# Second pass of a two-pass expert gather: the columns of expert_v are packed round the DMA engines by 0/1 matrices

## The chip, the cores and the metric

The kernel runs on all 8 cores of one Trainium2 chip. Each core computes 32 of the 256 tokens on its own; the cores exchange nothing. The metric is the device time of one execution, in microseconds (us), taken on the slowest core; lower is better. Each core has TensorE (PE), VectorE (DVE), ScalarE (ACT), GpSimd (POOL), the sync engine (SP) that issues the weight loads, and 16 DMA engines that all transfers share.

## What is computed

One layer of a streaming encoder: two gated mixers side by side (mLSTM and sliding-window attention), then a channel mixer (PEER) that picks experts for each token. All that the change touches lies in the last part:

```python
def peer(x, w_q, sub_keys, expert_u, expert_v):
    q = (xt @ w_q).reshape(T, P_HEADS, 2, P_HALF)          # 8 heads
    s = jnp.einsum('thcd,ckd->thck', q, sub_keys)
    v1, i1 = lax.top_k(s[:, :, 0], P_TOPK)                 # top 16 of 128, twice
    v2, i2 = lax.top_k(s[:, :, 1], P_TOPK)
    cand = (v1[..., :, None] + v2[..., None, :]).reshape(T, P_HEADS, P_TOPK * P_TOPK)
    best, pos = lax.top_k(cand, P_TOPK)                    # 16 experts a head
    e_idx = i1[pos // P_TOPK] * P_KEYS + i2[pos % P_TOPK]  # of 16384
    g = jax.nn.softmax(best, axis=-1)
    act = gelu(einsum('thkd,td->thk', expert_u[e_idx], x))
    return einsum('thk,thkd->td', g * act, expert_v[e_idx])
```

A row of expert_u or expert_v is 2048 float32, 8 KB. A core needs 32 tokens x 8 heads x 16 = 4096 rows of each.

## The kernel before, in words

The weights of the layer come in 164 loads of 1 MB that SP issues. After them the experts are done in two passes of 4 heads each. A pass has 128 rows (4 heads x 32 tokens, one per partition) and 16 columns, the 16 choices. One indirect DMA of POOL gathers one column: up to 128 rows of 8 KB, one into each partition. There are 13 buffers of 1 MB (`gather_buf`), used in turn by 68 gathers in the order of `gather_kind`: 16 of u and 16 of v for the first pass ("u", 0 and "v", 0), 2 of listed u rows ("list u"), 16 of u for the second pass, 8 of v, 2 of listed v rows, 8 of v. An index past the table makes the DMA leave that row out.

First pass. Every u row is fetched; DVE multiplies each column by the token (`dot(0, k)`) and sums it. Rows of v that several (token, head) pairs chose are fetched once: DVE compares names (`later_copies`), ACT counts (`counted`), DVE and PE find which copy fetches (`choose`, `place`, `keep`), and PE adds the weights of all copies (`merge`, `turn_merged`), which ACT spreads into matmul weights (`merged_out` and `spread` in `spread_out`). PE then multiplies each v column into the output (`values`).

Second pass. DVE does the routing (`routing(1)`), counts each expert by two one-hot tables (`hot`, PE's `table`, `count_up`) and writes a list of up to 256 experts that were chosen at least twice (`write_list`, semaphore `listed`). These are fetched once, in two columns. `find_listed` marks the entries that are on the list; their rows are left out of the 16 u columns and the 16 v columns. For the listed u rows PE turns them round and multiplies by the tokens (`list_products`), splits and looks them up (`split_products`, `look`, `add_looked`); for v it adds the weights to the list (`list_merge`). The v columns of either pass are stored with column k turned by 8k partitions (`rotated(ident_twice, k)`), by matmuls with a shifted identity (`place`, `place_all` for the indices; `turn_weights` for the weights).

The order of the work on each engine is written out by hand, as the last lines of each engine's function; an engine runs its list in order and waits on semaphores. POOL issues a gather when its indices are there and when the buffer, last used 13 gathers earlier, is free: v column j of the second pass waits for the dot of u column j + 3 (columns 0 to 7), the listed v columns for the dots of 11 and 12, v columns 8 to 10 for those of 13 to 15.

## Time and profile before

| | us |
|---|---|
| median of 3 runs (lowest, highest) | 713.45 (712.27, 715.63) |
| profiled execution, its own time | 716.17 |
| its span, core 3 (the slowest) | 714.4 |
| spans of the other cores, 0 to 7 without 3 | 709.3, 702.4, 714.1, 702.8, 708.1, 706.0, 712.3 |
| busy on core 3: PE, DVE, ACT, POOL | 591.0, 593.9, 450.0, 121.1 |
| DMA of core 3 | 232.21 MB, mean 325 GB/s |
| of it the gathers' queue | 9968 packets, 57.26 MB |

The span runs from the first to the last instruction of a core; what the profiled execution takes beyond it, 1.7 us, lies around the program. A timeline row is one instruction, or several alike in a row, with its start and its time in us, its engine, its line in the kernel before, the tile that it writes and those that it reads; in brackets stands how long its engine idled before it and who released it. In the names, `raw`, `gx`, `n`, `x` and `heads_buf` are gather buffers, `same` and `hot_a`/`hot_b` hold masks, `PS` is PSUM. A matmul in float32 is recorded as two.

### The profile page before, as it was taken

To read this page: it belongs to the slowest core of one execution; us is meant where nothing else is said; L and a number is where in the kernel's file an instruction comes from. 1 tells how busy PE (TensorE), PEld (TensorE's weight loads), DVE (VectorE), ACT (ScalarE), POOL (GpSimd) and SP (SyncE) were. 2 spreads that over 40 slices of the span, in tenths; PEclk is the share of its full clock that TensorE was granted. 3 is DMA by queue.
4 is the path that set the end of the run, shared out by engine and by line. 5 is a ranking of instruction groups with operands and counts; after the bars stand their busy time and mean duration, and the time that the engine had idled before them with its cause. 6 is when DMAs were issued, how large, how long until landed. Compare 5 with 4: busy or idle time off the path is not lost.

```text
span 714.4 us, 8602 instructions; the slowest of 8 cores (702.4 to 714.4 us)
## 1 busy us (share of the span) xinstructions
PE 591.0 (83%) x2916; PEld 413.3 (58%) x2916; DVE 593.9 (83%) x892; ACT 450.0 (63%) x621; POOL 121.1 (17%) x95
## 2 busy tenths in 40 slices
PE   2799999999979999999986998999849347498375
PEld 2667788888857766668964545433425333268331
DVE  4899787787798899989987988889889999857970
ACT  3787967766786788988976877777736841033000
POOL 1000000010010000000010000000046567166670
PEclk9999888888886999999997998999969657598578
DMA  8999999999999999999999999999999999799996
GB/s 279 343 300 342 344 347 327 312 290 301 328 294 304 310 336 340 333 347 326 349 334 350 335 339 336 344 347 337 340 340 339 345 338 327 251 316 339 332 327 231
DMA packets 34219, 232.21 MB, mean 325 GB/s; under 512 B 5757, under 2 KB 5773, under 8 KB 5973
## 3 DMA queue, kind: packets, MB, share of 16 engines
q1 hardware_dynamic: 24048, 174.34, 73.3%
q0 software_dynamic: 9968, 57.26, 23.8%
q8 instruction: 23, 0.38, 0.3%
q14 instruction: 20, 0.16, 0.1%
q10 hardware_dynamic: 160, 0.07, 0.1%
HBM read 245.97 MB, written 0.26 MB: 345 GB/s over the span
## 4 chain that ended last, share of the span: by engine, by line
PE 45%; DVE 23%; DMA 16%; issue 7%; ACT 6%; POOL 1%; POOLq 0%; DVEq 0%; SPq 0%; ACTq 0%
DMA raw<-in_units 12%; DVE wlo L1322 9%; PE PS L859 7%; PE PS L860 6%; PE PS L914 4%; PE PS L869 3%; PE PS L870 3%; PE PS L854 3%; PE PS L855 3%; PE PS L856 3%; ACT whi L535 3%; DMA gx<-in_expert_v,vidx 2%; DVE raw L1678 2%; PE PS L1045 2%; ACT same L807 2%
## 5 line engine op out<-in xcount | busy, mean ns | idle before, releaser
L1322 DVE TENSOR_TENSOR wlo<-raw,whi 128x1024 fp32r<-128x1024 f32 x328 | 387.2, 1225 | 47.2 <-PE PS L856 19.7
L535 ACT ACTIVATE whi<-raw 128x1024 fp32r<-128x1024 f32 x328 | 335.5, 1053 | 106.7 <-PE PS L856 32.4
L859 PE MATMUL PS<-whi,xt 128*128 128x512 f32 x288 | 128.1, 445 | 9.5 <-DVE wlo L1322 9.5
L860 PE MATMUL PS<-wlo,xt 128*128 128x512 f32 x288 | 121.6, 422 | 0.0
L859 PEld LDWEIGHTS PS<-whi,xt 128*128 128x128 f32 x288 | 60.4, 210 | 27.8 <-DVE wlo L1322 10.1
L860 PEld LDWEIGHTS PS<-wlo,xt 128*128 128x128 f32 x288 | 60.5, 210 | 9.7
L869 PE MATMUL PS<-whi,heads_t 128*64 128x512 f32 x128 | 57.5, 449 | 5.8 <-DVE wlo L1322 5.8
L870 PE MATMUL PS<-wlo,heads_t 128*64 128x512 f32 x128 | 53.7, 420 | 0.0
L914 PEld LDWEIGHTS PS<-const,ev 128*128 128x128 f32 (+1 forms) x272 | 37.6, 207 | 21.1 <-ACT ev L630 11.7
L914 PE MATMUL PS<-const,ev 64*128 64x32 f32 (+2 forms) x272 | 38.6, 287 | 12.0 <-ACT ev L630 8.7
L1678 DVE SCALAR_TENSOR_TENSOR raw<-raw,xw 128x2048 f32<-128x2048 f32 x17 | 38.4, 2289 | 5.1 <-DMA raw<-in_expert_u,eidx 4.7
L456 POOL TENSOR_TENSOR kt<-kt,sig 128x1024 f32<-128x1024 f32 x2 | 6.7, 3352 | 202.6 <-ACT sig L612 202.6
L869 PE MATMUL PS<-whi,xw_t 128*64 128x512 f32 x64 | 27.6, 432 | 12.5 <-DVE wlo L1322 12.0
L854 PE MATMUL PS<-whi,xt 128*128 128x512 f32 x80 | 34.8, 435 | 1.2 <-DVE wlo L1322 1.2
L856 PE MATMUL PS<-whi,xt 128*128 128x512 f32 x80 | 34.0, 425 | 0.0
L855 PE MATMUL PS<-wlo,xt 128*128 128x512 f32 x80 | 34.0, 425 | 0.0
L865 PE MATMUL PS<-whi,px 128*64 128x256 f32 x128 | 32.2, 291 | 0.1
L866 PE MATMUL PS<-wlo,px 128*64 128x256 f32 x128 | 31.7, 287 | 0.0
L869 PEld LDWEIGHTS PS<-whi,heads_t 128*64 128x64 f32 x128 | 18.6, 145 | 21.5 <-issue 12.0
L869 PE MATMUL PS<-whi,y_t 128*64 128x512 f32 x64 | 27.0, 422 | 2.4 <-DVE wlo L1322 2.3
L870 PE MATMUL PS<-wlo,xw_t 128*64 128x512 f32 x64 | 26.4, 413 | 0.0
L870 PE MATMUL PS<-wlo,y_t 128*64 128x512 f32 x64 | 26.0, 407 | 0.0
(374 smaller groups left out, 899.3 us busy)
## 6 DMA issues: line engine op xcount, KB each, us to landing
raw<-in_units SPq DMA_DIRECT2D x164, 1024.0 KB, 10.6
xs<-in_x_seq SPq DMA_DIRECT2D x2, 1024.0 KB, 7.9
raw<-in_expert_u,eidx POOLq DMA_INDIRECT x17
x<-in_x_own POOLq DMA_DIRECT2D x1, 256.0 KB, 7.6
out<-ev SPq DMA_DIRECT2D x1, 256.0 KB, 2.1
raw<-in_expert_v,vidx POOLq DMA_INDIRECT x14
gx<-in_expert_u,eidx POOLq DMA_INDIRECT x9
gx<-in_expert_v,vidx POOLq DMA_INDIRECT x9
```

The source lines that it names most:

```text
L535: act.activation(whi[:, u % HI, :], raw[:, n % RAW, (u % 2) * HW:(u % 2 + 1) * HW], ACT.Copy).then_inc(hi_made, 1)
L854: pe.matmul(o, xh, vh, start=first, stop=False)
L855: pe.matmul(o, xh, vl, start=False, stop=False)
L856: mm = pe.matmul(o, xl, vh, start=False, stop=last)
L859: pe.matmul(PS[:, b % 2, :], x, vh, start=first, stop=False)
L860: mm = pe.matmul(PS[:, b % 2, :], x, vl, start=False, stop=last)
L865: pe.matmul(o, x, vh[:, at], start=first and j == 0, stop=False)
L869: pe.matmul(PS[0:2 * OWN, b % 2, :], x, vh, start=first, stop=False)
L870: mm = pe.matmul(PS[0:2 * OWN, b % 2, :], x, vl, start=False, stop=last)
L914: mm = pe.matmul(fold_at(b)[:, i * w:(i + 1) * w], src[:, i * P:(i + 1) * P], f, start=True, stop=True)
L1322: dve.tensor_tensor(wlo[:, u % LO, :], raw[:, n % RAW, (u % 2) * HW:(u % 2 + 1) * HW], whi[:, u % HI, :].bitcast(F32), ALU.subtract).then_ ...
L1678: dve.scalar_tensor_tensor(rows, rows, 1.0, xw[:], ALU.mult, ALU.mult, accum_out=act_u[:, a, k:k + 1]).then_inc(dot_done, 1)
```

## The change

- A second-pass v column is no longer turned by 8k partitions but packed. DVE and PE sum, for each group of 8 partitions (`MEMBERS`), the rows of the first pass's v columns and of the second pass's u columns (`add_load`, `loads`), order the 16 groups by that number (`rank_rows`, `load_row`, `number_places`) and give every partition a place 1 to 128, one partition of each group in turn, the least loaded group first (`place_row`). For each column, DVE writes a 128x128 matrix of 0 and 1 in float32 (`move_rows`, 16 of them, `moved`) that sends the column's r-th row to place r. These matrices replace the shifted identities in `place_all` and `turn_weights`. The factor `alone` in `weights(1, h)` goes, since the matrix has no 1 for a listed entry.
- Two dots of the first pass, columns 4 and 9 (`PE_DOTS`), move from DVE to PE and ACT (`turn_own`, `turned_out`, `own_products`); DVE only takes the diagonal (`own_dot`).
- Order. DVE: the second pass's experts are worked out 16 at once; `weights(0, 1)` comes behind `write_list`; `find_listed` goes by quarters, each of which releases 4 u gathers; in the dots of the second pass `keep_all` and `split_products` stand behind dot 4 and `mask_lists` behind dot 5 (before: `mask_lists` and `keep_all` behind dot 1, `split_products` behind dot 5). PE: `values(0, 2)` before `merge(0, 3)`; the packing's sums before `values(0, 3)`; `list_products`, `place_all`, `name_columns(1)` in this order, where it was the names, the placing, the products. ACT: the turned listed rows are copied out ahead of the second pass's names.

DVE around the count of experts, before:

```order
L1663 TENSOR_SCALAR gate<-bv 128x16
L1742 TENSOR_TENSOR hot_a<-hk,h_t 128x2048
L1742 TENSOR_TENSOR hot_b<-hk,h_t 128x2048
L1688 SCALAR_TENSOR_TENSOR gate<-gate,gsum,act_g 128x8
L1696 CAST piece<-gate 128x8
L1698 TENSOR_TENSOR rest<-gate,piece 128x8
L1696 CAST piece<-rest 128x8
L1698 TENSOR_TENSOR rest<-rest,piece 128x8
L1696 CAST piece<-rest 128x8
L1702 TENSOR_TENSOR parts<-piece,const 128x768
L1748 TENSOR_SCALAR sq_t<-PS 128x128
```

and now:

```order
L1768 TENSOR_SCALAR gate<-bv 128x16
L1854 TENSOR_TENSOR hot_a<-hk,h_t 128x2048
L1854 TENSOR_TENSOR hot_b<-hk,h_t 128x2048
L1860 TENSOR_SCALAR sq_t<-PS 128x128
L1861 SCALAR_TENSOR_TENSOR sq_t<-const,sq_t 128x128
L1863 CAST h_t<-sq_t 128x128
L1865 COPY h_t<-PS 128x1
```

What stood between the one-hot tables and the count (L1688 to L1702, the weights of the first pass's second half) is gone from there and stands behind the list.

DVE between the marking of listed entries and the dots of the second pass, before:

```order
L1779 TENSOR_SCALAR hot_b,lists_sb<-h_t,name 128x256 x8
L1782 SCALAR_TENSOR_TENSOR eidx<-lists_sb,name 128x8
L1784 TENSOR_SCALAR choice<-lists_sb 128x8
L1785 TENSOR_SCALAR lists_sb<-lists_sb 128x8
L1786 SCALAR_TENSOR_TENSOR choice<-lists_sb,name 128x8
L1678 SCALAR_TENSOR_TENSOR raw,act_u<-raw,xw 128x2048 x2
L1794 TENSOR_SCALAR same<-names,h_t 128x2048 x2
L1800 CAST vidx<-PS 128x16
L1678 SCALAR_TENSOR_TENSOR raw,act_u<-raw,xw 128x2048 x2
```

and now:

```order
L1905 SCALAR_TENSOR_TENSOR load<-numbers,load_sb 128x1
L1911 TENSOR_TENSOR row_rank<-PS,lists_sb 128x16
L1912 SCALAR_TENSOR_TENSOR place_of<-PS,numbers 128x1
L1913 TENSOR_SCALAR load_sb<-PS 128x1
L1914 COPY load_sb<-PS 128x1
L1919 TENSOR_SCALAR sq_t,place_of<-PS,load_sb 128x16
L1922 TENSOR_TENSOR place_of<-place_of 128x1
L1929 TENSOR_SCALAR same<-PS,row_rank 128x128 x8
L1929 TENSOR_SCALAR merged_t<-PS,row_rank 128x128 x8
L1783 SCALAR_TENSOR_TENSOR raw,act_u<-raw,xw 128x2048 x4
L1783 SCALAR_TENSOR_TENSOR x,act_u<-x,xw 128x2048
L1943 TENSOR_SCALAR vidx<-PS 128x16
```

L1678 before and L1783 now is the dot. Ahead of the first dot stand now the packing's sums (L1904 to L1922) and the 16 matrices (L1929); the indices of v (`vidx`) are now taken behind five dots, with the names' masks (L1794 before) later still.

PE from the end of the first pass's weights to the listed products, before:

```order
L1149 MATMUL PS<-const,merged_t 128x32 x8
L1249 MATMUL PS<-raw,spread 32x512 x4
L1249 MATMUL PS<-x,spread 32x512 x4
L1249 MATMUL PS<-gx,spread 32x512 x12
L1249 MATMUL PS<-n,spread 32x512 x4
L1249 MATMUL PS<-heads_buf,spread 32x512 x4
L1249 MATMUL PS<-raw,spread 32x512 x4
L1117 MATMUL PS<-const,name 128x128 x16
L1191 MATMUL PS<-choice,ident_twice 128x2 x16
L1203 MATMUL PS<-const,raw 128x128 x32
L1211 MATMUL PS<-xw_t,same 128x64 x32
```

and now (L1220 to L1297 of the new file are the packing's sums, the four last v columns of the first pass, and the turning):

```order
L1243 MATMUL PS<-lists_sb,upto 128x16
L1248 MATMUL PS<-const,load_sb 128x16
L1254 MATMUL PS<-const,place_of 128x128
L1343 MATMUL PS<-gx,spread 32x512 x4
L1343 MATMUL PS<-n,spread 32x512 x4
L1343 MATMUL PS<-heads_buf,spread 32x512 x4
L1343 MATMUL PS<-raw,spread 32x512 x4
L1297 MATMUL PS<-const,raw 128x128 x32
L1305 MATMUL PS<-xw_t,same 128x64 x32
L1260 MATMUL PS<-choice,same 128x2 x8
L1260 MATMUL PS<-choice,merged_t 128x2 x8
L1167 MATMUL PS<-const,name 128x128 x16
```

L1117 before and L1167 now are the names, L1191 and L1260 the placing, L1203 and L1297 the turning of the listed rows, L1211 and L1305 their products.

The diff, cut to its core:

```diff
+PLACE_AT, TURNS, MEMBERS = 64, P // OWN, P // 16
+PE_DOTS = (4, 9)
 MASK_AT = [P * (TOP * k - k * (k - 1) // 2) for k in range(TOP + 1)]
 
 
@@ -225,6 +227,12 @@
...
+        moved = [same[:, MASK_AT[TOP] - 2 * 8 * P:MASK_AT[TOP]].bitcast(F32).rearrange("p (k c) -> p k c", k=8),
+                 merged_t[:, 8 * P:].rearrange("p (k c) -> p k c", k=8)]
...
+            def turned_out(i):
+
+                if i:
+                    act.wait_ge(lookup_mm, i)
+                for q in range(4):
+                    act.wait_ge(u_turned_mm, 4 * i + q + 1)
+                    act.activation(half_turned[q // 2][:, q % 2 * BLK:(q % 2 + 1) * BLK], PS[:, 4 + q, :], ACT.Copy
+                                   ).then_inc(u_turned_sb, 1)
+
...
+            def loads():
+
+                pe.wait_ge(load_set, 1)
+                for g in range(TURNS):
+                    pe.matmul(PS[:, 3, 0:2], members_twice[:, 0], load[:, g, :], start=(g == 0), stop=False)
+                pe.matmul(PS[:, 3, 0:2], members_twice[:, 0], load[:, TURNS, :], start=False, stop=True)
+                pe.matmul(PS[:, 3, PLACE_AT:PLACE_AT + TOP], upto[:, 0, :], alone, start=True, stop=True).then_inc(load_mm, 1)
+
+            def load_row():
+
+                pe.wait_ge(load_set, 2)
+                pe.matmul(PS[:, 3, PLACE_AT:PLACE_AT + P // MEMBERS], load_sb[:, 0:1].to_broadcast([P, P]),
+                          ident.rearrange("p (g s) -> p g s", s=MEMBERS)[:, :, 0], start=True, stop=True).then_inc(load_mm, 1)
+
+            def place_row():
+
+                pe.wait_ge(load_set, 3)
+                pe.matmul(PS[:, 3, P:2 * P], place_of[:, 0:1].to_broadcast([P, P]), ident, start=True, stop=True).then_inc(load_mm, 1)
+
             def place_all():
 
-                pe.wait_ge(flagged, 4)
+                pe.wait_ge(moved_set, TOP)
                 for k in range(TOP):
-                    mm = pe.matmul(PS[:, 1, 2 * k:2 * k + 2], rotated(ident_twice, k), choice[:, 1, k, :], start=True, stop=True)
+                    mm = pe.matmul(PS[:, 1, 2 * k:2 * k + 2], moved[k // 8][:, k % 8, :], choice[:, 1, k, :], start=True, stop=True)
                 mm.then_inc(placed_all, 1)
 
...
+            def turn_own(i):
+
+                k = PE_DOTS[i]
+                pe.wait_ge(*landed("u", 0, k))
+                if i == 0:
+                    pe.wait_ge(names_sb, 4)
+                for q in range(4):
+                    if i:
+                        pe.wait_ge(u_turned_sb, 4 * (i - 1) + q + 1)
+                    for j in range(4):
+                        mm = pe.transpose(PS[:, 4 + q, j * P:(j + 1) * P], gather_buf[k][:, (4 * q + j) * P:(4 * q + j + 1) * P], ident)
+                    mm.then_inc(u_turned_mm, 1)
+
+            def own_products(i):
+
+                if i:
+                    pe.wait_ge(dot_done, PE_DOTS[i - 1] + 1)
+                for kc in range(KC):
+                    if kc % 4 == 0:
+                        pe.wait_ge(u_turned_sb, 4 * i + kc // 4 + 1)
+                    mm = pe.matmul(PS[:, 3, i * 2 * OWN:(i + 1) * 2 * OWN], half_turned[kc // 8][:, kc % 8 * P:(kc % 8 + 1) * P],
+                                   xw_t[:, kc, :].bitcast(F32), start=(kc == 0), stop=(kc == KC - 1))
+                mm.then_inc(lookup_mm, 1)
+
             def list_products():
 
-                pe.wait_ge(names_sb, 8)
+                pe.wait_ge(spread_done, TOP)
+                pe.wait_ge(moved_set, TOP)
...
+            own_products(0)
+            turn_own(1)
             pe.wait_ge(list_set, 1)
             place(0, 0)
+            own_products(1)
             place(0, 1)
             merge(0, 0)
             merge(0, 1)
@@ -1280,14 +1378,17 @@
             row_of_each()
             list_out()
             merge(0, 2)
+            turn_merged(0, 2)
+            values(0, 2)
             merge(0, 3)
-            turn_merged(0, 2)
             turn_merged(0, 3)
-            values(0, 2)
+            loads()
+            load_row()
+            place_row()
             values(0, 3)
+            list_products()
+            place_all()
             name_columns(1)
-            place_all()
-            list_products()
             look()
             list_merge(0)
             turn_weights(0)
...
+            def add_load():
+
+                dve.wait_ge(upto_set, 8)
+                dve.tensor_reduce(load_sb[:, 0:1], last[:, 0, :], AX.X, ALU.add)
+                dve.tensor_copy(load[:, TURNS, 1:2], numbers[:, 0:1])
+                step(dve.tensor_scalar(alone, listed_slot, -1.0, 1.0, ALU.mult, ALU.add))
+                dve.tensor_reduce(load[:, 0:TURNS, 0], alone.rearrange("p (g k) -> p g k", g=TURNS), AX.X, ALU.add)
+                dve.scalar_tensor_tensor(load[:, TURNS, 0:1], numbers[:, 0:1], 1.0 / 1024, load_sb[:, 0:1], ALU.mult, ALU.add
+                                         ).then_inc(load_set, 1)
+
+            def rank_rows():
+
+                dve.wait_ge(load_mm, 1)
+                dve.tensor_tensor(row_rank[:], PS[:, 3, PLACE_AT:PLACE_AT + TOP], alone, ALU.mult)
+                dve.scalar_tensor_tensor(place_of[:, 0:1], PS[:, 3, 1:2], -2.0, numbers[:, 1:2], ALU.mult, ALU.add)
+                dve.tensor_scalar(load_sb[:, 1:2], PS[:, 3, 0:1], -1.0 / 32, None, ALU.add)
+                dve.tensor_copy(load_sb[:, 0:1], PS[:, 3, 0:1]).then_inc(load_set, 1)
+
+            def number_places():
+
+                dve.wait_ge(load_mm, 2)
+                step(dve.tensor_scalar(often[:, 0:P // MEMBERS],
+                                       PS[:, 3, PLACE_AT:PLACE_AT + P // MEMBERS], load_sb[:, 1:2],
+                                       None, ALU.is_lt, ALU.add, accum_out=place_of[:, 1:2]))
+                dve.tensor_tensor(place_of[:, 0:1], place_of[:, 0:1], place_of[:, 1:2], ALU.add).then_inc(load_set, 1)
+
+            def move_rows():
+
+                dve.wait_ge(load_mm, 3)
+                dve.wait_ge(merge_turned, 4)
+                for k in range(TOP):
+                    dve.tensor_scalar(moved[k // 8][:, k % 8, :], PS[:, 3, P:2 * P], row_rank[:, k:k + 1], None, ALU.is_equal
+                                      ).then_inc(moved_set, 1)
 
             def mask_lists():
 
...
                 dve.tensor_tensor(list_spread, of[:, :, 2], list_spread, ALU.add).then_inc(weights_set, 1)
 
             for k in range(TOP):
-                dot(0, k)
+                if k in PE_DOTS:
+                    own_dot(PE_DOTS.index(k))
+                else:
+                    dot(0, k)
                 if k == 3:
                     dve.wait_ge(list_mm, 1)
                     dve.tensor_copy(place_col, PS[:, 1, 0:2 * LISTS].rearrange("p (n c) -> p n c", c=2)[:, :, 0]
                                     ).then_inc(list_set, 1)
-                if k in (5, 6, 9, 10):
-                    choose(0, (5, 6, 9, 10).index(k))
-                if k in (6, 7, 10, 11):
-                    keep(0, (6, 7, 10, 11).index(k))
-                if k == 7:
+                if k in (6, 7, 11, 12):
+                    choose(0, (6, 7, 11, 12).index(k))
+                if k == 8:
                     weights(0, 0)
-                if k in (3, 7):
-                    for j in range(2 * k - 6, 2 * k + 2):
+                if k in (3, 6):
+                    for j in range(0 if k == 3 else 8, 8 if k == 3 else TOP):
                         later_copies(0, j)
+                if k in (6, 9, 12, 13):
+                    keep(0, (6, 9, 12, 13).index(k))
             routing(1)
             hot()
-            weights(0, 1)
             count_up()
             write_list()
-            find_listed(0)
-            find_listed(1)
+            weights(0, 1)
+            for g in range(4):
+                find_listed(g)
+            add_load()
+            rank_rows()
+            number_places()
+            move_rows()
             for k in range(TOP):
                 dot(1, k)
-                if k == 1:
+                if k == 4:
+                    keep_all()
+                    split_products()
+                if k == 5:
                     mask_lists()
-                    keep_all()
-                if k == 5:
-                    split_products()
                 if k == 8:
                     add_looked(0)
                 if k == 9:
```

## Rows read from the trace of the kernel before

**Rows 1.** Core 3, stretches; after the engines: granted clock, DMA share, GB/s.

```profile
610.00:620.00 10.00, 2.88 (x20) 2.26 (x20) 8.71 (x21) 0.00 (x0) 0.00 (x0) 0.50 0.92 325
...
620.00:630.00 10.00, 9.19 (x48) 6.40 (x48) 8.38 (x48) 1.79 (x6) 4.64 (x5) 0.80 0.61 210
...
640.00:650.00 10.00, 10.00 (x79) 10.00 (x77) 6.20 (x8) 5.55 (x12) 5.12 (x5) 0.83 1.00 346
...
700.00:710.00 10.00, 6.03 (x52) 0.99 (x41) 0.00 (x0) 0.00 (x0) 0.00 (x0) 1.00 0.75 275
```

**Rows 2.** POOL, core 3: start us, us, line, operation, [idle before <-releaser].

```profile
527.10 1.07 POOL L507 DMA_INDIRECT gx<-in_expert_u,eidx  x1 [27.50 <-DVE eidx L1641]
...
621.55 1.00 POOL L513 DMA_INDIRECT raw<-in_expert_u,h_t  x1 [16.26 <-DVE h_t L1770]
...
675.75 2.28 POOL L513 DMA_INDIRECT raw<-in_expert_v,vidx  x1 [3.97 <-DVE raw L1678]
```

**Rows 3.** DVE, core 3, first pass and second routing, same columns.

```profile
564.09 2.28 DVE L1678 SCALAR_TENSOR_TENSOR heads_buf<-heads_buf,xw 128x2048 f32<-128x2048 f32 x1
...
599.27 0.08 DVE L1678 DVE_READ_ACCUMULATOR gx<-gx,xw 128x1 f32 x1
...
603.81 0.18 DVE L1628 TENSOR_SCALAR ba<-bi 128x8 uint32<-128x8 uint32 x1
...
605.99 0.08 DVE L1621 MATCH_VALUE_LOAD cand<-bv,cand 128x8 f32 x1
...
616.36 0.28 DVE L1748 TENSOR_SCALAR sq_t<-PS 128x128 f32<-128x128 f32 x1
...
620.60 0.16 DVE L1770 TENSOR_SCALAR h_t<-h_t 128x2 uint32<-128x2 f32 x1
```

**Rows 4.** DVE, core 2, second routing.

```profile
596.69 0.48 DVE L1612 MAX8 tv<-sc 128x8 f32<-128x128 f32 x2
```

**Rows 5.** DVE, core 3, second pass.

```profile
622.53 0.48 DVE L1779 TENSOR_SCALAR_CACHE_REDUCE hot_a<-h_t,name 128x256 bf16<-128x256 f32 x1
...
634.59 2.36 DVE L1678 SCALAR_TENSOR_TENSOR raw<-raw,xw 128x2048 f32<-128x2048 f32 x1 [4.73 <-DMA raw<-in_expert_u,eidx]
...
645.30 2.28 DVE L1678 SCALAR_TENSOR_TENSOR raw<-raw,xw 128x2048 f32<-128x2048 f32 x1
...
656.85 0.22 DVE L1806 COPY ev<-PS 128x64 f32<-128x64 f32 x1 [2.62 <-PE PS L1211]
...
662.96 2.29 DVE L1678 SCALAR_TENSOR_TENSOR n<-n,xw 128x2048 f32<-128x2048 f32 x1
...
683.73 2.29 DVE L1678 SCALAR_TENSOR_TENSOR raw<-raw,xw 128x2048 f32<-128x2048 f32 x1
```

**Rows 6.** PE, core 3, same columns.

```profile
557.66 1.06 PE L1264 MATMUL PS<-x,const 32*32 32x512 f32 x8
...
614.33 1.89 PE L1164 MATMUL PS<-hot_b,hot_a 128*128 128x128 bf16 x16 [10.68 <-DVE hot_b L1742]
...
621.82 6.67 PE L1140 MATMUL PS<-same,parts 128*96 128x512 bf16 x28
...
637.19 3.84 PE L1117 MATMUL PS<-const,name 128*128 128x128 f32 x32
...
640.87 3.63 PE L1191 MATMUL PS<-choice,ident_twice 128*128 128x2 f32 x32
...
644.36 5.36 PE L1203 MATMUL PS<-const,raw 128*128 128x128 f32 x32
...
649.55 7.26 PE L1211 MATMUL PS<-xw_t,same 128*128 128x64 f32 x64
...
695.48 3.64 PE L1249 MATMUL PS<-raw,ev 128*32 128x512 f32 x16
...
698.89 2.88 PE L1249 MATMUL PS<-raw,spread 128*32 128x512 f32 x24
...
710.15 1.07 PE L1249 MATMUL PS<-gx,spread 128*32 128x512 f32 x8 [0.64 <-DMA gx<-in_expert_v,vidx]
```

127 lines of the change are left out of this document (83 added, 44 removed).

## The prediction

> **What bounds the kernel now.** I read the cores first, then core 3, the slowest, by stretches, then its POOL, DVE and PE in order of time. The stretches say that the last part is one stream of gathers: where it runs undisturbed, in 640 to 650, the core moves 346 GB/s. The reader is to see where it does not: the DMA engines are busy 0.92 of 610 to 620, 0.61 of 620 to 630 and 0.75 of 700 to 710 [rows 1]. The first hole is 0.8 + 3.9 = 4.7 us, the tail 2.5 us. The hole has a name in POOL's rows: the first listed gather waited 16.26 us for DVE's list, and was issued at 621.55 [rows 2]. DVE did not idle on the way there: dots up to 599.27, then the routing, the tables, the list at 620.76 [rows 3]. The tail is the time in which some engines have emptied their share and others have not. PE takes the last column at 710.15, and 3.2 us behind its end (711.22) the span ends [rows 6].
>
> But the engines have more than one thing in front of them. A v column of the second pass is issued only when a dot has freed its buffer: POOL waited 3.97 us for one at 675.75 [rows 2]. And behind the last dot (683.73 + 2.21 = 685.94, rows 5) DVE and PE have work that no DMA shortens: they reach the listed v columns at 695.48, 9.5 us later; those take 3.64, and the eight last v columns cost 0.96 each (24 records in 2.88) [rows 6]. That is 9.54 + 3.64 + 7.7 = 20.9 us of pure work behind the last dot, which would end at 706.8, only 4.4 us before PE's real end. This slack is the most that a better stream can give while the last dot stays where it is.
>
> **The change part by part.** All sums are in core 3's span.
>
> *To the list.* Two dots of 2.2 us go (the rows' 2.28 less the overlap with the next), two diagonals of 0.3 come (a DVE operation of 128x64 out of PSUM took 0.22, and an accumulator's read 0.08) [rows 3, 5]. PE is free at 557.66 + 1.06 = 558.7, at the full clock, since those 8 records took what 8 took at 710.15 in a stretch at 1.00 [rows 1, 6]. Half of the turning of listed rows is at most 2.7 and half of their products 3.6 [rows 6]: the first diagonal can start at 565.0, and DVE reaches it at 564.1. So 0.9 of wait: -4.4 + 0.6 + 0.9 = -2.9. Bounds: -3.8 with no wait, and about +2 if PE ran at half clock there and ACT's four more copies each time held up the counts that `choose` waits for; I take the near end. The experts at once: the stretch 603.81 to 605.99 goes [rows 3], and the remaining one gets wider by at most 0.7: -1.5. Moving `weights(0, 1)` from between tables and count gives nothing: PE's table ran from 614.33 for 1.89, and the count began at 616.36 [rows 3, 6]; the weights stood in its shadow. Sum: the list 4.4 us sooner, at 616.3, and the hole nearly closed. POOL's new constants cost nothing: they stand ahead of the first gather, before which POOL idled 27.50 us [rows 2]; without that cover they would delay it by the time of some six short instructions.
>
> *From the list to the first dot.* Before, DVE had marked everything at 634.59 - 4.73 = 629.86 and then waited for data until 634.59 [rows 5]. Now: weights 2.2 (618.5), marking 8.0 (0.40 for each of 16, from 622.53 on, and the small steps; 626.5), sums 0.9 (627.4). Then it waits for PE. PE may start `merge(0, 2)` at 618.5: 12 of the 28 merges that took 6.67, the first at low clock, so 3.6 (622.1); ACT's copy, the turning and the first spread 2.0; four v columns at 1.07 (628.5); `merge(0, 3)` 3.4, copy and turning 1.5 (633.4); the sums 12 records at 0.11 as in L1191 (634.8) [rows 6]. Three answers between DVE and PE at 0.5 to 0.7 each: 636.6. The 16 matrices: nearest is a compare of 128x128 out of PSUM in 0.28 (L1748, rows 3), some 0.21 in a row of them; with 256 columns and a sum it was 0.47 [rows 5]. So 3.4, at most 7.5; I take 3.7. First dot at 640.3, against 634.59: 5.7 us later, though its data come earlier.
>
> *From the first dot to the last.* Before, DVE waited in this part too: dot 2 came only at 645.30, the split only at 656.85 [rows 5]. So the late start is made good: five dots end at 651.4. Now it waits for the places. PE has the four last v columns done at 640.9 and starts the listed products, 12.5 us before (644.36 to 656.85), of which part ran below full clock; bounds 10.8 and 14.5, I take 11.6 (652.5). Placing 3.6 (656.1). DVE idles 4.7. Split 1.7, dot 5 2.2, masks by 662.0 (names 3.84 on PE and a copy), dots 6 to 8: 668.6, against 662.96 + 2.21 = 665.17 before [rows 5, 6]. From there on it is the same work less 0.2 for `alone`: the last dot ends 3.3 us later, at 689.2. Bounds: as before (0), and 10 later with the dearest matrices and products.
>
> *The gathers.* The list runs 4.4 ahead, but v column 7 waits for dot 10, which is 3.3 late: issue at 679 instead of 675.75. The queue in front of the engines covers it. The packed columns give back of the 2.5 us of tail most, so the last landing comes near 706.
>
> *The end.* 689.2 + 20.9 - 0.2 (the second half's factor) = 709.9, against 711.22: **-1.3 us**. The gain of the DMA engines is there, but DVE and PE take the bound. The profiled execution took 716.17 (1.7 around its span), which would become 714.9. The median of the runs shown is 2.7 below it, so the forecast is 713.45 - 1.3 = **712.1**. Other cores do not take over: their DVE and PE work is the same, and core 2, the next, begins its second routing at 596.69, 2.6 us before core 3 [rows 3, 4].
>
> **Rivals.** (a) *The gain comes through.* The products run at full clock, the matrices at 0.21, the exchanges are short, and the last dot ends where it did. Then 685.7 + 20.7 = 706.4, -4.8: 708.6. For it: much PE time before stood at full clock. Against it: the order puts placing and names behind the products, and DVE has only five dots to fill 15 us.
>
> (b) *The groups of 8 partitions are not what one DMA engine serves*: slower. The gathers' queue moved 57.26 MB, 6990 rows; without the 16 full columns that is 95 rows a gather, 5.9 an engine. Packed, they lie in the first six partitions of each eight. If an engine served two runs of four partitions, one engine would get 8 rows where its neighbour gets 4, in each of 16 columns: 2.1 rows above the mean, 16 times, at 8192 B / (346/16 GB/s) = 0.379 us: 12.7 us [rows 1]. The last column would land 12.7 - 4.4 = 8.3 us later, PE's end likewise, and the time would be 713.45 + 8.3 = 721.8. No row shows which partitions an engine serves; against it stands only that an unpacked column is indifferent to it. The Trainium skill, DMA: Bandwidth & Descriptors, section The descriptor swizzle, states this very grouping for a 128-partition transfer (engine 0 writes partitions 0 to 3 and 32 to 35); by that page the time would be 721.8, by groups of eight 712.1. It is stated for a plain 1 MiB transfer, these are indirect ones, and no run here shows it yet.
>
> (c) *The packing is dear.* Matrices at 0.47 and products at 14.5 us: +3.8 + 2.9 on the last dot, 689.2 + 6.7 + 20.7 = 716.6, +5.4: 718.8; with half of it 715.5. For it: PE falls to a clock of 0.50 to 0.80 in stretches with gaps [rows 1], and now it waits for 16 matrices between its parts. From 1.3 us of extra lateness on it eats the gain.
>
> **How the numbers follow.** The forecast 0.53 (710 to 715), (a) 0.22 (707 to 710), (b) 0.08, (c) 0.17 (715 to 719). A measurement of this kernel tells 0.5%, 3.6 us, from no change: faster means below 709.9, slower above 717.0. Faster: (a) and 0.03 at the forecast's edge, 0.25. Slower: (b) and 0.10 of (c), 0.18. The same: 0.57. Range 707.5 to 717.5, which leaves out a few hundredths of (a), (b) and the upper half of (c).
>
> **What would show it.** Right: POOL's first listed issue near 617; DMA share above 0.9 in 620 to 630; first dot near 640; one DVE wait of 4 to 5 us for PE's placing ahead of `vidx`; last dot near 689; the last v columns on PE back to back, hardly waiting for DMA; the tail of the DMA share steep. Wrong: dots that wait for nothing at 651 and end by 686 (a); a DMA tail of 10 us at half the engines (b); matrices over 5 us or the products over 13 (c). The forecast also falls if the first diagonal waits for several us, as the list then does not move.

## The result, and the profile after

The changed kernel takes **722.36 us** (median of 4 runs, 721.53 to 723.02) where before takes 714.52 in the same session (4 runs, 712.27 to 715.63): a ratio of **1.0122 [1.0097, 1.0147]**, slower. The prediction, 712.1 us and "the same", was wrong. On another chip the ratio was 1.0171 [1.0142, 1.0199], so one pair of kernels differs by half a per cent from chip to chip.

Which core is slowest differs from run to run. In the profile of before it was core 3, which issued its first u gather at 527.10 us [rows 2]. After the change the same core issues it at 517.02 and still ends later, with a span of 718.5 us. The late start of before goes with a lower clock and not with the kernel: the same core ran at a granted clock of 0.81 in 100 to 250 us where it has 0.98 after the change, and its DMA engines moved 310 GB/s there instead of 339 (first before, then after):

```profile
100.00:250.00 150.00, 143.71 (x591) 116.54 (x590) 121.61 (x141) 107.66 (x130) 6.71 (x2) 0.81 0.99 310
...
100.00:250.00 150.00, 140.31 (x640) 107.62 (x640) 135.66 (x165) 114.95 (x151) 6.36 (x2) 0.98 1.00 339
```

So the two profiles are compared here from marks in each core, and the runs by the mean of the eight cores' spans.

Core 3 after the change, by stretches (to be read against [rows 1]; the last three numbers of a row are the granted clock, the busy share of the DMA engines, and GB/s):

```profile
core 3: us, PE busy (x) PEld busy (x) DVE busy (x) ACT busy (x) POOL busy (x), PEclk, DMA share, GB/s
610.00:620.00 10.00, 8.88 (x42) 3.81 (x44) 4.93 (x28) 1.41 (x5) 4.78 (x5) 0.53 0.98 322
620.00:630.00 10.00, 8.26 (x50) 5.81 (x43) 0.77 (x7) 1.41 (x5) 2.17 (x3) 0.81 0.93 313
630.00:640.00 10.00, 10.00 (x78) 6.08 (x78) 9.90 (x21) 4.22 (x9) 6.14 (x4) 0.85 0.39 108
650.00:660.00 10.00, 7.96 (x40) 7.76 (x40) 5.15 (x13) 3.67 (x5) 4.65 (x4) 0.65 0.98 344
660.00:670.00 10.00, 2.51 (x32) 2.30 (x32) 9.93 (x13) 0.30 (x1) 5.22 (x3) 0.52 0.56 191
670.00:680.00 10.00, 6.11 (x40) 5.11 (x44) 9.76 (x16) 0.55 (x2) 3.89 (x3) 0.50 0.60 223
690.00:700.00 10.00, 7.64 (x48) 5.51 (x52) 2.81 (x10) 0.50 (x2) 4.63 (x5) 0.56 0.98 320
700.00:710.00 10.00, 7.15 (x52) 1.28 (x44) 0.00 (x0) 0.00 (x0) 0.00 (x0) 0.84 0.56 235
```

Before, the hole stood in 620 to 630 (0.61). Counted from the first u gather, which core 3 issues 10.1 us sooner now, its place is 610 to 620, and there the share is 0.98: the hole is gone. But new ones stand behind it: 0.39, 0.56, 0.60, and the last 10 us of gathers run at 0.56. Its GpSimd (POOL) rows, against [rows 2]; in brackets the idle time ahead and who ended it:

```profile
517.02 1.07 POOL L530 DMA_INDIRECT gx<-in_expert_u,eidx  x1 [25.12 <-DVE eidx L1742]
...
605.45 0.99 POOL L536 DMA_INDIRECT raw<-in_expert_u,h_t  x1 [12.11 <-DVE h_t L1882]
...
632.75 1.00 POOL L536 DMA_INDIRECT gx<-in_expert_u,eidx  x1 [9.87 <-PE PS L1343]
...
637.66 1.94 POOL L536 DMA_INDIRECT heads_buf<-in_expert_u,eidx  x1 [0.27 <-PE PS L1297]
...
663.04 2.29 POOL L536 DMA_INDIRECT gx<-in_expert_v,vidx  x1 [5.19 <-DVE gx L1783]
...
676.84 2.29 POOL L536 DMA_INDIRECT raw<-in_expert_v,vidx  x1 [3.97 <-DVE raw L1783]
```

The listed gather waits 12.11 us for the list instead of 16.26. But behind it GpSimd waits 9.87 us for a buffer that PE's values of the first pass hold, and later 5.19 and 3.97 for buffers that dots hold; of these only the 3.97 stood there before [rows 2]. For the turning of the listed rows (L1297) it waits no more (0.27); before, that wait was 4.07:

```profile
648.66 2.01 POOL L513 DMA_INDIRECT raw<-in_expert_u,eidx  x1 [4.07 <-PE PS L1203]
```

VectorE (DVE), against [rows 3, 5]:

```profile
604.50 0.16 DVE L1882 TENSOR_SCALAR h_t<-h_t 128x2 uint32<-128x2 f32 x1
...
627.70 0.18 DVE L1911 TENSOR_TENSOR row_rank<-PS,lists_sb 128x16 f32<-128x16 f32 x1 [12.63 <-PE PS L1243]
...
630.10 2.16 DVE L1929 TENSOR_SCALAR same<-PS,row_rank 128x128 f32<-128x128 f32 x8 [0.89 <-PE PS L1254]
...
634.24 2.28 DVE L1783 SCALAR_TENSOR_TENSOR raw<-raw,xw 128x2048 f32<-128x2048 f32 x1
...
651.74 0.17 DVE L1943 TENSOR_SCALAR vidx<-PS 128x16 uint32<-128x16 f32 x1 [6.36 <-PE PS L1260]
...
658.62 1.42 DVE L1937 TENSOR_SCALAR same<-names,h_t 128x2048 bf16<-128x2048 uint16 x2 [2.91 <-ACT names L830]
...
684.81 2.29 DVE L1783 SCALAR_TENSOR_TENSOR raw<-raw,xw 128x2048 f32<-128x2048 f32 x1
```

The waits: 12.63 us for PE's sums, 6.36 for the placing ahead of `vidx`, 2.91 for the names. The last dot starts at 684.81. Between the names' masks and it VectorE never waits; in the new kernel no dot of the second pass waits for its rows, on any core. TensorE (PE), against [rows 6]:

```profile
606.90 4.71 PE L1190 MATMUL PS<-same,parts 128*96 128x512 bf16 x12 [0.97 <-DVE parts L1814]
...
614.65 1.94 PE L1343 MATMUL PS<-raw,spread 128*32 128x512 f32 x8 [0.38 <-ACT spread L809]
...
620.57 3.33 PE L1190 MATMUL PS<-same,parts 128*96 128x512 bf16 x16
...
625.56 1.22 PE L1241 MATMUL PS<-load,members_twice 128*128 128x2 f32 x8
...
635.07 3.71 PE L1297 MATMUL PS<-const,raw 128*128 128x128 f32 x32
638.62 7.26 PE L1305 MATMUL PS<-xw_t,same 128*128 128x64 f32 x64
645.71 2.58 PE L1260 MATMUL PS<-choice,same 128*128 128x2 f32 x16
648.15 3.55 PE L1260 MATMUL PS<-choice,merged_t 128*128 128x2 f32 x16
651.56 6.39 PE L1167 MATMUL PS<-const,name 128*128 128x128 f32 x32
```

The two merges, which before stood together in 6.67 us, now stand apart (4.71 and 3.33) with a turning and four v columns between them; the sums follow at 625.56 only, then the four last v columns of the first pass (629.99 to 635.14), and from 635.07 on list turning and products, placing and names in a row. The end of PE's work:

```profile
706.08 1.07 PE L1343 MATMUL PS<-x,spread 128*32 128x512 f32 x8 [1.43 <-DMA x<-in_expert_v,vidx]
708.56 1.94 PE L1343 MATMUL PS<-gx,spread 128*32 128x512 f32 x8 [1.42 <-DMA gx<-in_expert_v,vidx]
...
713.52 1.77 PE L1343 MATMUL PS<-gx,spread 128*32 128x512 f32 x8 [0.55 <-DMA gx<-in_expert_v,vidx]
```

The last columns wait for data, 1.43, 1.42 and twice 0.55 us, and come 2.48 us apart. They waited before too:

```profile
706.58 1.06 PE L1249 MATMUL PS<-gx,spread 128*32 128x512 f32 x8 [1.71 <-DMA gx<-in_expert_v,vidx]
```

There they came 1.7 to 2.8 us apart. The last three now also take 1.77 to 1.94 us instead of 1.07, at a granted clock of 0.50 to 0.54 in 708 to 714.

The same in the mean over the eight cores. Each time counts from the moment at which the first row of the core's first u gather starts on a DMA engine, worked out core by core from the traces. "Hole" is the idle time of the mean DMA engine from 120 us on to 12 us before the last landing, "tail" that of the last 12 us. Before and after come from one chip, the others from other chips or hours, so "end" can be compared across them to within some 2 us only. Runs in which the cores of a die were longer at a lower clock are left out of all ratios and means of runs below; in this table, which has one execution a kernel, the numbers in brackets leave out the cores whose granted clock stayed at 0.81 or less for most of the time from the first gather on (two cores, but four in no_packing and packed_by_4_and_4_all_rows).

| kernel | list | first dot | v indices | last dot | end | hole | tail |
|---|---|---|---|---|---|---|---|
| before | 90.0 | 103.9 | 115.1 | 153.6 | 186.4 | 1.2 | 3.9 |
| after | 85.6 | 113.3 | 130.7 | 163.7 | 197.4 | 9.5 | 6.0 |
| after_again | 85.8 | 113.5 | 130.9 | 163.6 | 198.0 | 9.3 | 6.0 |
| packed_by_4_and_4_all_rows | 87.4 | 115.9 | 134.5 (131.3) | 167.4 (163.9) | 197.4 (193.8) | 10.1 (7.6) | 1.8 |
| turned_same_work | 86.1 | 114.1 | 132.0 (130.9) | 164.9 (163.8) | 195.0 (194.1) | 9.2 (8.6) | 2.1 |
| no_packing | 86.7 | 103.9 | 129.9 (127.6) | 162.8 (160.5) | 193.2 (190.5) | 8.7 (6.5) | 2.3 |
| no_packing_old_order | 86.1 | 103.3 | 118.8 (117.9) | 158.3 (156.9) | 189.6 (188.7) | 6.9 (5.1) | 2.9 |
| merges_together_again | 86.9 | 103.6 | 113.5 | 151.9 | 184.4 | 1.4 | 3.8 |
| packed_old_order | 85.6 | 113.6 | 122.5 (121.3) | 161.4 (159.5) | 191.4 (189.5) | 6.2 (4.9) | 1.6 |
| after_merges_together | 86.6 | 106.5 | 127.3 | 158.7 | 195.9 | 5.4 | 7.0 |
| right_groups_merges_together | 86.6 | 106.5 | 127.7 | 159.2 | 189.6 | 1.7 | 1.7 |
| turn_place_names | 87.0 | 105.1 | 117.1 | 149.1 | 186.1 | 0.7 | 4.4 |
| turn_place_names_packed | 86.9 | 104.9 | 121.1 | 154.5 | 185.7 | 1.3 | 2.2 |
| turn_place_names_own_dots | 89.5 | 104.5 | 116.6 | 150.2 | 187.3 | 0.3 | 3.9 |
| own_dots_again | 88.8 | 103.9 | 116.5 | 149.3 | 187.0 | 0.6 | 4.0 |

The list is 4.4 us sooner and the end 11.0 us later.

### The profile page after: what moved, and what is told of

It is laid out like the page before. It is cut to its first block, busy times and chain, and to the rows that moved or that the text cites. A ratio compares the mean times of both kernels' runs of the same rounds, so it can differ in the third digit from the quotient of the medians.

```text
span 720.6 us, 8860 instructions; the slowest of 8 cores (710.3 to 720.6 us)
## 1 busy us (share of the span) xinstructions
PE 600.6 (83%) x3028; PEld 412.5 (57%) x3028; DVE 595.4 (83%) x904; ACT 451.1 (63%) x629; POOL 120.7 (17%) x101
## 4 chain that ended last, share of the span: by engine, by line
PE 40%; DVE 24%; DMA 20%; issue 7%; ACT 6%; POOL 1%; POOLq 0%; DVEq 0%; SPq 0%; ACTq 0%
DMA raw<-in_units 12%; DVE wlo L1423 11%; PE PS L909 6%; PE PS L910 5%; PE PS L919 4%; DMA raw<-in_expert_u,eidx 3%; PE PS L920 3%; ACT whi L558 3%; DMA gx<-in_expert_v,vidx 3%; PE PS L964 3%; PE PS L904 2%; PE PS L906 2%; PE PS L905 2%; PE PS L1095 2%; DMA xs<-in_x_seq 2%
## 5 line engine op out<-in xcount | busy, mean ns | idle before, releaser
L909 PE MATMUL PS<-whi,xt 128*128 128x512 f32 x288 | 122.1, 424 | 10.5 <-DVE wlo L1423 10.4
L910 PE MATMUL PS<-wlo,xt 128*128 128x512 f32 x288 | 115.8, 402 | 0.0
L909 PEld LDWEIGHTS PS<-whi,xt 128*128 128x128 f32 x288 | 55.5, 193 | 31.0 <-DVE wlo L1423 13.8
L910 PEld LDWEIGHTS PS<-wlo,xt 128*128 128x128 f32 x288 | 55.7, 193 | 9.2
L964 PE MATMUL PS<-const,ev 64*128 64x32 f32 (+2 forms) x272 | 36.5, 277 | 15.4 <-ACT ev L653 11.3
L964 PEld LDWEIGHTS PS<-const,ev 128*128 128x128 f32 (+1 forms) x272 | 34.8, 194 | 24.9 <-ACT ev L653 14.7
L1783 DVE SCALAR_TENSOR_TENSOR raw<-raw,xw 128x2048 f32<-128x2048 f32 x16 | 35.8, 2286 | 0.0
L904 PE MATMUL PS<-whi,xt 128*128 128x512 f32 x80 | 32.4, 406 | 2.2 <-DVE wlo L1423 2.2
L906 PE MATMUL PS<-whi,xt 128*128 128x512 f32 x80 | 31.5, 393 | 0.0
L905 PE MATMUL PS<-wlo,xt 128*128 128x512 f32 x80 | 31.2, 390 | 0.0
L536 POOL DMA_INDIRECT raw<-in_expert_v,vidx x14 | 25.3, 1806 | 10.8 <-DVE raw L1783 4.0
## 6 DMA issues: line engine op xcount, KB each, us to landing
raw<-in_expert_v,vidx POOLq DMA_INDIRECT x14, 10.8
```

Of the source, the lines that this page charges most:

```text
L904: pe.matmul(o, xh, vh, start=first, stop=False)
L905: pe.matmul(o, xh, vl, start=False, stop=False)
L906: mm = pe.matmul(o, xl, vh, start=False, stop=last)
L909: pe.matmul(PS[:, b % 2, :], x, vh, start=first, stop=False)
L910: mm = pe.matmul(PS[:, b % 2, :], x, vl, start=False, stop=last)
L964: mm = pe.matmul(fold_at(b)[:, i * w:(i + 1) * w], src[:, i * P:(i + 1) * P], f, start=True, stop=True)
```

## The experiments

Three theories stood at the start: G, a DMA engine serves four partitions and the four that lie 32 further, so the packing loads engines unevenly; H, it serves 8 neighbours, as the changed kernel assumes; C, the late dots cost it all. Beside the ratio (slowest core) each run gives a finer measure: the mean of the eight cores' spans over its runs, less that of before on the same chip, with twice the standard error. Differences between kernels that ran on different chips are less sure than this error says, since the pair of before and after itself gave 1.0122 on one chip and 1.0171 on another (some 3.5 us). All kernels are the changed one with the edit shown; the edits are given by their core, partly in words.

| kernel | chip | ratio [95%] | mean of the cores, us |
|---|---|---|---|
| after_again | 10 | 1.0171 [1.0142, 1.0199] | +11.6 ± 1.2 |
| turned_same_work | 1 | 1.0125 [1.0038, 1.0212] | +8.0 ± 1.9 |
| after_merges_together | 12 | 1.0116 [1.0025, 1.0207] | +8.7 ± 2.6 |
| packed_by_4_and_4 (rows left out) | 1 | 1.0031 [0.9994, 1.0067] | +3.5 ± 1.4 |
| packed_by_4_and_4_all_rows | 10 | 1.0066 [1.0032, 1.0100] | +6.3 ± 1.9 |
| packed_old_order | 10 | 1.0088 [1.0051, 1.0125] | +4.6 ± 1.1 |
| no_packing | 1 | 1.0033 [1.0002, 1.0064] | +3.2 ± 1.5 |
| no_packing_old_order | 10 | (2 runs) | +2.8 ± 0.7 |
| right_groups_merges_together | 12 | 0.9965 [0.9927, 1.0003] | +0.4 ± 1.3 |
| turn_place_names_packed | 7 | 0.9966 [0.9927, 1.0005] | -1.9 ± 1.5 |
| turn_place_names | 7 | 0.9983 [0.9951, 1.0016] | -2.3 ± 1.7 |
| turn_place_names_own_dots | 7 | 0.9943 [0.9906, 0.9980] | -1.7 ± 1.1 |
| own_dots_again | 12 | 0.9975 [0.9935, 1.0015] | -2.0 ± 0.9 |
| merges_together | 7 | (2 runs) | -2.9 ± 2.1 |
| merges_together_again | 12 | 0.9962 [0.9925, 0.9999] | -3.3 ± 1.3 |

The ± of no_packing_old_order is too small: its two runs happened to agree within 0.1 us.

```diff
+ phase 1: all 128 rows         phase 2: partitions with p mod 8 < 4
+ phase 3: p mod 4 < 2          phase 4: p in 0..31 and 64..95
```

> A kernel of gathers alone, in place of the whole computation (its output is rows of expert_u): four phases of 16 gathers each, every phase waiting for the one before. Phase 1 fetches all 128 rows a gather, phase 2 the partitions p with p % 8 < 4, phase 3 those with p % 4 < 2, phase 4 the partitions 0 to 31 and 64 to 95; phases 2 to 4 are 64 rows a gather. Theory G (one DMA engine serves 4 partitions and the 4 that lie 32 further): phase 2 puts 8 rows on each of 8 engines, about 16 x 8 x 0.31 to 0.38 = 40 to 49 us at a DMA share near 0.5; phases 3 and 4 put 4 rows on each of 16 engines, 20 to 30 us at a share near 1. Theory H (8 neighbouring partitions an engine, as the change takes it): phases 2 and 3 alike, 20 to 30 us, and phase 4 40 to 49 us at 0.5.

Core 3, one stretch inside each phase (a row reads: engines' busy times, clock, DMA share, GB/s):

```profile
core 3: us, DVE busy (x) POOL busy (x), PEclk, DMA share, GB/s
20.00:80.00 60.00, 0.00 (x0) 2.47 (x3) 1.00 0.92 215
96.00:128.00 32.00, 0.00 (x0) 7.40 (x8) 1.00 0.51 204
142.00:200.00 58.00, 0.00 (x0) 8.39 (x9) 1.00 0.98 123
214.00:244.00 30.00, 0.00 (x0) 8.29 (x9) 1.00 0.98 219
```

With the rows of phase 2 half of the engines work (0.51); in phases 3 and 4, with as many rows each, all do (0.98). So G holds: the partitions whose number has a bit of 4 unset, which are half of every eight neighbours, belong to 8 engines, and partitions 0 to 31 and 64 to 95 to all 16. By the Trainium skill, DMA: Bandwidth & Descriptors, section The descriptor swizzle, engine 0 writes partitions 0 to 3 and 32 to 35 of a 1 MiB transfer to 128 partitions; the trace agrees with this grouping for these gathers (0.51 against 0.98). One expectation failed: phase 3 took not 20 to 30 us but some 70 (its first gather is issued at 132.68, that of phase 4 at 204.56), with all engines busy at 123 GB/s. Which engines serve which partitions does not hang on that.

**The same levelling over the right groups.** `packed_by_4_and_4` changes the groups. It leaves out the first 24 places of each column (a base of 305 where 281 belongs), so its time is that of fewer rows and counts for the tail's shape only; `packed_by_4_and_4_all_rows` has the base put right.

```diff
- members: 8k .. 8k+7;  first place of a row: base=57
+ members: 4j .. 4j+3 and the four that lie 32 further;  base=281+512*b-448*(b%2), b = p // 32
```

> The changed kernel with other groups: the sums and the places take partitions 4a to 4a+3 and 4a+32 to 4a+35 as one group instead of 8 neighbours; the work on DVE and PE is the same. Theory G: the tail of the DMA share (0.48 to 0.58 from 702 to 710 on core 3) becomes steep, and the time falls by 7 to 9 us, to 713 to 716. Theory C (the late dots and the waits among DVE, PE and POOL cost it all): 720 to 724, as the changed kernel.

> The changed kernel with one thing else: the rows are levelled over groups of 4 partitions and the 4 that lie 32 further, instead of 8 neighbours, and every row is read (packed_by_4_and_4 left out the first 24 places of each column). Theory G (an engine serves 4 and 4): all 16 engines work until about 2 us from the end of the gathers, the idle share of the last 12 us falls from 6.0 us to about 2, and first gather to end falls from 197.4 to about 194 to 195. Theory H (8 neighbours): the tail grows and the time with it, above 197. Theory C (only late dots): no change, 197.4.

Measured on one chip: 0.0105 less of ratio than after_again and 5.3 us less in the mean of the cores (+11.6 to +6.3, so 5.3 ± 2.2). The tail's idle time fell from 6.0 to 1.8 us, and the end, on the four cores at full clock, from 198.0 to 193.8 (194 to 195 expected). H falls, and so does C as far as it says that the late dots cost it all. My expected 2 to 3 us was too low by the runs; 6.3 us of loss stay, so C is right about a part. packed_by_4_and_4 had a median of 718.0 us, above the 713 to 716 expected, though it fetches fewer rows.

> The changed kernel itself, for the comparison on this chip: 1.2% above before, first gather to end 197.4 us in the mean over the cores, eight of sixteen engines for the last 9 us.

Measured: 1.7% above before, not 1.2%; first gather to end 198.0 us, and an idle time of 6.0 us in the last 12, as in the first profile.

**The work of packing without its effect.** `turned_same_work` computes loads, ranks and matrices but writes the turn of before into them.

```diff
- row_rank = rank among the unlisted * alone
+ row_rank = (p + 8k) wrapped * alone;  place_of = p + 1
```

> The changed kernel with the same sums, exchanges and 16 matrices, but with numbers in them that make each matrix equal to the shifted identity of before, so that v columns are turned by 8k partitions and not packed. Theory G: like packed_by_4_and_4 but with the old uneven tail, 713 to 717. Theory C: 720 to 724. The difference from the changed kernel is the placing alone.

**No packing at all.** Turned diagonals again, no sums, no matrices; the order of both engines stays that of the changed kernel.

```diff
- add_load(); rank_rows(); number_places(); move_rows()
+ alone = 1 - listed;  choice = (listed*EXPERTS + name, alone)
- moved[k // 8][:, k % 8, :]
+ rotated(ident_twice, k)
```

> The changed kernel without the packing: no sums, no exchanges, no matrices, shifted identities again; the two dots on PE and the new orders of DVE and PE stay. Theory G with the small cost of the packing that the prediction gave: 709 to 714. Theory C: 708 to 713, and then turned_same_work minus this one is the price of the packing's work, 8 us or more; by theory G that difference is 0 to 4 us.

turned_same_work +8.0, no_packing +3.2, both on one chip: the packing's work costs 4.8 ± 2.4. What it does with the wrong groups would be 3.6 ± 2.2 more (after_again, +11.6), but that run was on another chip, so this difference is not shown by itself; the tail agrees, at 2.1 us of idle time against 6.0. Both expectations missed. turned_same_work had a median of 720.9 us, where theory C had it (720 to 724) and not theory G (713 to 717), and no_packing 719.1, above what either theory gave. So G and C each hold a part, and something is left that neither names: a kernel without any packing is still slower than before, though its list is sooner and its first dot comes at the same time (103.9). What it has late are the v indices (129.9 instead of 115.1; 127.6 on the cores at full clock) and a hole of 8.7 us (6.5). So the order of the second pass has a price of its own.

**The order, first part.** `no_packing_old_order`: names, placing, list products on TensorE, and the indices behind dot 2, as in before. `packed_old_order` does the same with the packing over the right groups.

```diff
-            list_products(); place_all(); name_columns(1)
+            name_columns(1); place_all(); list_products()
-                if k == 4: keep_all(); split_products()
-                if k == 5: mask_lists()
+                if k == 1: mask_lists(); keep_all()
+                if k == 5: split_products()
```

> As no_packing, but the second pass stands in the order of before: TensorE writes the names, places the v names and then makes the list products, and VectorE takes the v indices behind dot 2 instead of behind dot 5. The two dots on TensorE and the sooner list stay. Mean over the cores, counted from a core's first u gather: before had its v indices at 115.1 us, its last dot at 153.6 and its end at 186.4; no_packing 129.9, 162.8 and 193.2. Theory O (the new order of the second pass, which makes the v indices late, costs the 6.8 us): indices near 113, last dot near 151, end near 184, which is 2 us under before. Theory T (the two dots on TensorE and what they move cost it): the end stays near 193, though the indices come sooner. Half and half would be near 189.

> Packing with groups of the 4 partitions 32b..32b+31 taken as 4 and the 4 that lie 32 further (partition p with p+32), so that engines and not 8 neighbours are levelled, all rows read, and the second pass in the order of before (names, placing, list products; indices behind dot 2). Theory O: the first dot waits for the sums as in after (near 113 us from the first gather), the indices follow about 10 us later (near 123), the last dot near 160, and the end near 190, with a tail that falls from 15 engines to none within 3 us: between no_packing_old_order and after. Theory T: near 195. If packing is worth what the tail shows (idle of the last 12 us 1.7 instead of 3.9), it can not pay for a first dot that is 9 us late.

The indices moved from 129.9 to 118.8, but the end only from 193.2 to 189.6, and the mean of the cores hardly (+2.8 with two runs). O explains at most half. packed_old_order came where O had it (first dot 113.6, indices 122.5, last dot 161.4, end 191.4), 1.7 ± 2.2 us under packed_by_4_and_4_all_rows in the mean of the cores, which the noise covers. Something else was left: GpSimd and TensorE of no_packing_old_order, on core 3, whose clock reaches 1.00 (core 5, of which the expectations below speak, ran at 0.81 at most there, where the placing took it 4.53 us instead of 3.63, and its wait of 10.42 us cannot be set against a core at 1.00):

```profile
608.18 1.00 POOL L536 DMA_INDIRECT raw<-in_expert_u,h_t  x1 [12.12 <-DVE h_t L1879]
...
642.51 2.34 POOL L536 DMA_INDIRECT raw<-in_expert_u,eidx  x1 [7.68 <-PE PS L1296]
```

```profile
609.64 4.19 PE L1190 MATMUL PS<-same,parts 128*96 128x512 bf16 x12 [0.97 <-DVE parts L1811]
...
621.30 3.33 PE L1190 MATMUL PS<-same,parts 128*96 128x512 bf16 x16
...
632.06 3.84 PE L1167 MATMUL PS<-const,name 128*128 128x128 f32 x32
```

```profile
640.00:650.00 10.00, 10.00 (x78) 10.00 (x76) 8.42 (x8) 5.66 (x9) 6.37 (x4) 0.83 0.46 150
```

GpSimd waits 7.68 us for the listed rows to be turned (L1296), because their buffers are the next to be filled, and the DMA share falls to 0.46. TensorE comes to the names, and behind them and the placing to that turning, only 632.06 - 608.18 = 23.9 us after the listed gather was issued. Merge 3 starts 11.7 us behind merge 2.

**The order, second part.** `merges_together`: one edit more.

```diff
-            merge(0, 2); turn_merged(0, 2); values(0, 2)
-            merge(0, 3); turn_merged(0, 3); values(0, 3)
+            merge(0, 2); merge(0, 3); turn_merged(0, 2); turn_merged(0, 3)
+            values(0, 2); values(0, 3)
```

> no_packing_old_order with one thing undone: merges 2 and 3 stand together on TensorE again, then both turnings, then the values, as in before. In no_packing_old_order (core 5) the stretch from merge 2 to the last value took 607.96 to 631.29 = 23.3 us against 16.5 us in before (611.95 to 628.41), and GpSimd then waited 10.42 us for the turned list rows, against 2.34. Theory M (the interleaved merges hold TensorE up, so that the list rows' buffers come free late): names start near 625, the wait shrinks to about 4 us, and first gather to end falls from 189.6 to 185 or 186. Theory T (the two dots on TensorE cost it): no change, 189 to 190.

> No packing, names and placing in the order of before, merges together, the two dots on TensorE, the sooner list. The mean of the cores' spans stood at -2.6 us against before with 2 undisturbed runs, no_packing_old_order at +2.8. Theory M: again -2 to -3, ratio of the slowest core 0.995 to 0.998. If the first result was the chance of two runs: near 0.

The same core of merges_together_again:

```profile
611.34 1.00 POOL L536 DMA_INDIRECT raw<-in_expert_u,h_t  x1 [12.11 <-DVE h_t L1878]
...
639.67 1.72 POOL L536 DMA_INDIRECT raw<-in_expert_u,eidx  x1 [3.54 <-PE PS L1295]
```

```profile
612.79 7.11 PE L1189 MATMUL PS<-same,parts 128*96 128x512 bf16 x28 [0.97 <-DVE parts L1810]
...
628.59 3.84 PE L1166 MATMUL PS<-const,name 128*128 128x128 f32 x32
```

```profile
640.00:650.00 10.00, 8.21 (x75) 8.07 (x73) 6.50 (x13) 3.14 (x5) 8.07 (x7) 1.00 0.96 315
```

Names 628.59 - 611.34 = 17.3 us behind the listed gather, 6.6 us less; the wait is 3.54 instead of 7.68, and the DMA share 0.96 instead of 0.46. It is so on every core: 6.8 to 7.7 us of wait on the six cores at full clock, against 2.5 to 5.4 on the eight of merges_together_again. The hole falls from 6.9 (5.1 on those six) to 1.4 us and the end from 189.6 (188.7) to 184.4, a little under the 185 to 186 expected. The mean of the cores falls by some 6 us (+2.8, from two runs only, to -3.3), across two chips, so the size is less sure than the mechanism. M is shown, and T (that the two dots on TensorE cost it) has fallen, for they are in this kernel too.

**Both causes undone in the changed kernel itself**, first the merges' order, then with the right groups too. With the merges the packing's sums move: they now stand ahead of eight v columns and not of four.

```diff
-            merge(0, 2); turn_merged(0, 2); values(0, 2)
-            merge(0, 3); turn_merged(0, 3); loads(); load_row(); place_row()
-            values(0, 3)
+            merge(0, 2); merge(0, 3); turn_merged(0, 2); turn_merged(0, 3)
+            loads(); load_row(); place_row()
+            values(0, 2); values(0, 3)
```

> The changed kernel with one thing undone: merges 2 and 3 together on TensorE, then both turnings, the sums and exchanges, then the eight v columns. Mean of the eight cores' spans against before on the same chip: the changed kernel stood at +11.6 us. Theory M (apart, the merges cost 5 us whatever stands behind them): +6 to +7, with DMA idle between 120 us and the tail down from 9.4 to 5 or 6 us; the eight-engine tail of 9 us stays. Theory O (what costs is the placing behind the products; it hides the merges): no change, +10 to +12, since the v indices stay behind dot 5 and the gathers wait for them instead.

> after_merges_together with the rows levelled over 4 partitions and the 4 that lie 32 further. The grouping took 5.3 us off the mean of the cores' spans (+11.6 to +6.3) in the changed kernel. If the two effects add: +1 to +2 against before; if they overlap (both only fill the same wait): +4 to +6. The tail falls from 15 engines within 3 us either way.

| mean of the cores, us | merges apart | merges together |
|---|---|---|
| groups of 8 neighbours | +11.6 | +8.7 |
| groups of 4 and 4 | +6.3 | +0.4 |

Each edit takes off part and both nearly all. The left column is from one chip and the right from another. So the groups' share is compared within a chip, 5.3 ± 2.2 or 8.3 ± 2.9, while the merges' share, 2.9 ± 2.9 or 5.9 ± 2.3, and the sum, 11.2 ± 1.8, are compared across chips and are less sure. With both undone the result is near what "the two effects add" gave (+1 to +2) and not what "they overlap" gave (+4 to +6). The merges alone did not decide between M (+6 to +7) and O (+10 to +12), as +8.7 ± 2.6 reaches both; the hole fell from 9.5 to 5.4 us, as M had it. In these packed kernels the share of the merges is also not that of freed buffers alone: the sums come sooner with them, and the first dot comes at 106.5 instead of 113.3. The tails of core 5 of the two, by 2 us (first after_merges_together, then right_groups_merges_together):

```profile
704.00:706.00 2.00, 0.61 (x12) 0.13 (x8) 0.00 (x0) 0.00 (x0) 0.00 (x0) 1.00 0.50 213
...
708.00:710.00 2.00, 1.06 (x8) 0.19 (x8) 0.00 (x0) 0.00 (x0) 0.00 (x0) 1.00 0.51 213
710.00:712.00 2.00, 1.07 (x8) 0.19 (x8) 0.00 (x0) 0.00 (x0) 0.00 (x0) 1.00 0.51 217
```

```profile
702.00:704.00 2.00, 1.51 (x16) 0.24 (x8) 0.00 (x0) 0.00 (x0) 0.00 (x0) 1.00 1.03 311
704.00:706.00 2.00, 1.07 (x8) 0.19 (x8) 0.00 (x0) 0.00 (x0) 0.00 (x0) 1.00 0.77 270
706.00:708.00 2.00, 1.06 (x8) 0.19 (x8) 0.00 (x0) 0.00 (x0) 0.00 (x0) 1.00 0.29 115
```

In the first the share stands at 0.50 for 8 us: 8 of the 16 engines. In the second it goes from 1.03 to 0.29 within 4 us.

**A version meant to spare GpSimd its waits.** `turn_place_names` is merges_together with a third order: first what frees the listed rows' buffers, then the indices, then the rest. `turn_place_names_packed` has the packing over the right groups in it, its exchanges between values and dots; `turn_place_names_own_dots` has all dots of the first pass on VectorE, and with them the places of `choose`, `keep` and the first weights of before.

```diff
-            name_columns(1); place_all(); list_products()
+            turn_list(); place_all(); name_columns(1); list_products()
+                if k == 4: keep_all()
+                if k == 6: mask_lists()
+                if k == 7: split_products()
```

> merges_together with a third order for what follows on TensorE: turning the list rows, placing the v names, writing the names, then the list products; VectorE takes the indices behind dot 5, the masks behind dot 7 and the split behind dot 8. No packing. Theory F (GpSimd must never wait for a buffer: first free the list rows, then give the indices): no wait of GpSimd over 3 us between the list and the v gathers; DMA idle between 120 us and the tail falls from 6.9 us to 1 to 2; first gather to end 181 to 184, that is 2 to 5 us under before (186.4), and a median some 0.4% under before. If instead the products now come too late, there is a DMA hole near 660 to 680 and the end stays at 186 to 189.

> turn_place_names with the packing put back in: levelled by groups of 4 partitions and the 4 that lie 32 further, the sums on TensorE beside the first values, VectorE's exchanges ahead of dots 1 and 2 and the 16 matrices behind dot 2. Theory F: packing then hides in VectorE's waits for rows; it costs at most 2 us at the indices and gives 2 us of the tail (idle of the last 12 us 2.3 to 1.7), so the end is 181 to 184, equal to turn_place_names within 1.5 us. If packing still holds up the chain, the end is 3 us or more above turn_place_names.

> turn_place_names with all sixteen dots of the first pass on VectorE, as in before. Theory T (the two dots on TensorE bring nothing or cost): the end is no later than in turn_place_names, 181 to 184 from the first gather. Theory S (each dot taken off brings the list sooner): routing(1) starts 2 to 3 us later (68.7 instead of 66.3 us from the first gather), the list comes near 88 instead of 86, and the end is 1 to 2 us later than in turn_place_names.

> The same kernel as turn_place_names_own_dots on another chip: all dots on VectorE, the sooner list, merges together, turning, placing, names, products, no packing. It stood at 0.9943 [0.9906, 0.998]. If the gain is real: 0.993 to 0.997 again with an upper end below 1; if it was the chip: within 0.2% of 1. Mean of the cores' spans: -1 to -2 us.

merges_together itself, on another chip than its repetition, had the same marks (v indices 113.3, last dot 152.0, end 184.5). In turn_place_names the holes are gone (0.7 us), and the end has hardly moved against merges_together: -2.3 ± 1.7 and -3.3 ± 1.3. Theory F, which expected no wait of GpSimd over 3 us and an end at 181 to 184, fell: a wait of 4.5 to 5.2 us for PE's values stayed (cores 0, 3, 5 and 6), and the end came at 186.1. With no hole left, what remains is the time of the bytes and the tail; no run tried that explanation by itself. Packing over the right groups takes 2.2 us off the tail of the profile, and the indices come 4.0 us later; the mean of the cores says 0.4 ± 2.3, nothing that can be told. The two dots on TensorE bring the list 1.8 to 2.5 us sooner and the end not measurably (-2.3 against -1.7 and -2.0). The ratios of these kernels lie 0.2 to 0.6% below 1: the intervals of turn_place_names_own_dots and of merges_together_again end below 1 (0.9980 and 0.9999), the repetition of the former does not (0.9975, to 1.0015, where 0.993 to 0.997 was expected). In the mean of the cores all of them are below before by more than their error. So a version that beats both kernels is likely, and its gain is about the 0.5% that can just be told.

## Why the prediction was wrong, step by step

*To the list: right.* Predicted 4.4 us sooner, 2.9 by the dots and 1.5 by the experts at once. Mean of the cores: the list at 85.6 instead of 90.0, of which 1.5 lie between routing(1) and the list (21.3 to 19.8). The hole at the list closed (0.98 in 610 to 620); the 0.93 in 620 to 630 that the prediction's sign asked for is met, but stands at another place of the work, as the core started 10.1 us sooner.

*From the list to the first dot: right mechanism, too short.* Counted on core 3 from the start of routing(1) (599.27 before [rows 3], 584.68 after), I had the first dot at +43.9; it came at +49.6. DVE was ready where I had it, and PE late, at a granted clock of 0.53 in 610 to 620: merge 2 took 4.7 us instead of 3.6, copy, turning and first spread 3.0 instead of 2.0, the four columns 5.9 instead of 4.4. The sums took 2.1 instead of 1.4, the exchanges 2.4 instead of 1.8, the 16 matrices 4.1 instead of 3.7.

*From the first dot to the last: mis-sized.* The wait ahead of `vidx` was 6.36 instead of 4.7: placing took 6.0 us instead of 3.6, while turning and products, at 10.6, stayed a little under my lower bound of 10.8. The names took 6.39 instead of 3.84 and held VectorE for 2.91, of which my sum had about 0.6. From there to the last dot VectorE ran without a pause, as forecast. So the lateness is made of 5.7 us to the first dot, 1.7 at the placing and 2.3 at the names: from routing(1) on, the last dot ended at +102.3; I had +92.8, before +86.7.

*The gathers: the step that failed.* "The queue in front of the engines covers it" was wrong. I had written in the step before that PE would have the last v columns of the first pass done at 640.9, where before began its names at 637.19, and had read only what DVE waits for in that. GpSimd waits for these columns too, since their buffers take the next u rows: 9.87 us, and a DMA share of 0.39. Before, the share was 1.00 in 640 to 650 [rows 1], which is about the same place counted from the first gather. The cause, merges set apart with the packing's sums behind them, was in my sum as PE time; that it delays buffers was not. The later holes, 0.56 and 0.60 in 660 to 680, are the step before come back: the v gathers wait there for dots that are late. The price of the merges' order is 2.9 to 5.9 us by the runs, across chips and with the first dot's 6.8 us in it.

*The packed columns give back the tail: failed.* The tail grew, from 3.9 to 6.0 us of idle time. What I had given 0.08 as rival (b) is what happens. Its price, 8.3 us on the time, agrees with the result (721.8 against 722.36) by luck: it gives the groups 12.7 us, takes 4.4 off for the sooner list and has nothing for the late dots. The runs give the groups 5.3 to 8.3 us, and the rest comes from the order and from the packing's work. Rival (c), a dear packing, holds beside it: turned_same_work against no_packing is 4.8 ± 2.4, though not by the terms that it named: the matrices took 4.1 us, turning and products 10.6.

*The end: failed.* I had "DVE and PE take the bound" behind the last dot, 20.9 us. It took 715.29 - 687.02 = 28.3 us on core 3 (25.3 before), with PE waiting for data at each of the last four columns and 8 of 16 engines busy: the DMA engines had the bound.

*The core.* The profile of before was led by a core whose gathers began late (527.10), and I put the change's sum on it as if that were the kernel's own lateness. The core had lost that time at a granted clock of 0.81 in 100 to 250. Counted from the first gather, the eight cores had their list at 88.0 to 91.6 us, the two late ones (2 and 3) no later than the others; after the change all cores issued their first gather between 513 and 519 us.

## What to carry to other kernels

Where a buffer ring feeds gathers, follow every holder of a buffer, not only the engine whose wait you shorten: a step moved ahead on TensorE (here a turning and four columns between two merges) can stop GpSimd's issue 8 to 20 us later. Before a layout is levelled over the DMA engines, measure which partitions an engine serves with a kernel of gathers alone; one short run settled here what the chance of 0.08 had hidden. And once the DMA stream had no hole, further reordering of the compute engines moved nothing that could be told here: the kernels with holes of 0.3 to 1.4 us ended within 3 us of each other.

## What the runs showed of the hardware

- Rows of an indirect gather that are left out free nothing for the other engines: a gather of 64 rows with p mod 8 < 4 keeps 8 of 16 engines busy (0.51, 204 GB/s), one with partitions 0 to 31 and 64 to 95 all (0.98, 219 GB/s); both read expert_v.
- All engines busy is not all engines fast: 64 rows with p mod 4 < 2 moved at 123 GB/s with a share of 0.98, where phase 4 moved as many at 219. The rows that neighbouring partitions read lie 1 MB apart in both, but the first reads expert_u and the second expert_v. Phase 1, all rows of expert_u, moved 215 GB/s at a share of 0.92, where the kernel's stream has 346 at 1.00 [rows 1]. The cause was not tried, and partitions, table and addresses are not told apart.
- TensorE's granted clock fell in the middle of unbroken work, and not at a pause alone. After the change PE worked without a break from 629.99 to 657.95. The first half of the placing (products of two columns) took 2.58 us, the second 3.55, and the names right behind it 6.39, at 0.58 of full clock on average in 651.6 to 658.0. The same 32 products of names took 3.84 before [rows 6] and in merges_together_again.
- The place of a piece in the order went with its price on every core: the names took 3.8 us on all eight cores before and 5.4 to 6.7 after, the placing 3.6 and 5.4 to 6.1, while the turning of the listed rows, which moved ahead of both, fell from 5.4 on most cores to 3.7 on all. So a duration of before is not safe for a piece that is moved.
